# Reordering ScalarE's weight scalings and the head of a recurrence tile in a two-block transformer kernel

**Profiler page.** The page is one execution under the profiler, slowest core; times in us unless marked ns, Lnnn a source line. Parts: engine busy times, 40 slices in busy tenths (PEclk is TensorE's granted clock), DMA queues, the critical chain, the costliest instruction groups (busy, mean ns, idle before and its releaser), DMA issues.

```text
span 1588.1 us, 17891 instructions
## 1 busy us (share of the span) xinstructions
PE 1389.8 (88%) x6820; PEld 891.0 (56%) x6820; DVE 683.6 (43%) x1228; ACT 395.7 (25%) x632; POOL 107.3 (7%) x42
## 2 busy tenths in 40 slices
PE   5998877679977999999999999589978877699997
PEld 2444466568544444444444444277656546399985
DVE  3035566355454222223222222464355544477763
ACT  0111332321011222212212222245321102244443
POOL 0013223740000000000000000000000000000000
PEclk9999857779778999999999999779957989699999
DMA  8772121531280999999999998645340114145552
GB/s 310 229 235 82 37 84 56 186 129 54 97 336 0 366 422 420 409 416 421 413 414 419 419 410 333 224 155 176 88 76 1 55 71 141 53 146 187 184 194 86
DMA packets 95600, 338.70 MB, mean 213 GB/s; under 512 B 10088, under 2 KB 36361, under 8 KB 66746
## 3 DMA queue, kind: packets, MB, share of 16 engines
q1 hardware_dynamic: 84178, 319.08, 52.5%
q10 hardware_dynamic: 11113, 18.37, 4.2%
q0 software_dynamic: 256, 0.52, 0.1%
HBM read 332.94 MB, written 1.05 MB: 210 GB/s over the span
## 4 chain that ended last, share of the span: by engine, by line
PE 76%; DVE 14%; DMA 3%; ACT 3%; issue 2%; POOL 1%; ACTq 1%; DVEq 0%; POOLq 0%
PE bank L1699 15%; PE bank L1303 10%; PE bank L1715 7%; PE bank L1318 6%; PE bank L1319 6%; PE bank L1320 5%; PE bank L1662 2%; PE bank L1330 2%; PE bank L1663 2%; PE bank L1680 2%; PE bank L1682 2%; POOL ring L2092 1%; DMA ada_ring<-in_ada_w 1%; PE bank L1520 1%; DMA ring<-in_ada_w 1%
## 5 line engine op out<-in xcount | busy, mean ns | idle before, releaser
L1303 PE MATMUL bank<-ring,xT 128*128 128x512 f32 (+3 forms) x480 | 198.9, 571 | 7.0 <-DVE xT L2128 3.3
L1303 PEld LDWEIGHTS bank<-ring,xT 128*128 128x128 f32 x480 | 95.3, 216 | 100.1 <-issue 90.2
L1715 PE MATMUL bank<-dn,tmp 128*64 128x512 f32 x528 | 120.6, 598 | 0.0
L2651 DVE TENSOR_TENSOR xT<-bank,mod 128x512 fp32r<-128x512 f32 x66 | 45.7, 692 | 157.9 <-ACT mod L1050 150.6
L2644 DVE SCALAR_TENSOR_TENSOR tmp<-silu_c,rc,bank 128x256 f32<-128x256 f32 x33 | 22.6, 684 | 196.7 <-ACT silu_c L1037 191.4
L1318 PE MATMUL bank<-mod,w_high 128*128 128x256 f32 x352 | 99.3, 282 | 2.6 <-DVE xT L3046 2.6
L1319 PE MATMUL bank<-xT,w_high 128*128 128x256 f32 x352 | 99.2, 282 | 0.0
L1320 PE MATMUL bank<-mod,ring 128*128 128x256 f32 x352 | 98.8, 281 | 0.0
L3033 DVE TENSOR_TENSOR ring<-ring,w_high 128x1024 fp32r<-128x1024 f32 x66 | 77.8, 1222 | 22.0 <-ACT w_high L1244 20.2
L2092 POOL TENSOR_TENSOR ring<-ring 128x2048 f32<-128x2048 f32 x16 | 72.8, 4548 | 79.8 <-ACT ring L943 79.4
L1715 PEld LDWEIGHTS bank<-dn,tmp 128*64 128x64 f32 x528 | 35.0, 136 | 68.3 <-issue 68.3
(11 more groups left out here) (584 smaller groups left out, 2566.9 us busy)
## 6 DMA issues: line engine op xcount, KB each, us to landing
dn<-in_exp_w_down SPq DMA_DIRECT2D x66, 1024.0 KB, 10.3
ring<-in_exp_w_gate SPq DMA_DIRECT2D x34, 1024.0 KB, 9.2
ring<-in_exp_w_up SPq DMA_DIRECT2D x34, 1024.0 KB, 11.3
gu_odd<-in_exp_w_gate SPq DMA_DIRECT2D x32, 1024.0 KB, 9.9
gu_odd<-in_exp_w_up SPq DMA_DIRECT2D x32, 1024.0 KB, 11.9
ring<-in_w_ffn_in SPq DMA_DIRECT2D x22, 1024.0 KB, 5.1
ring<-in_ada_w SPq DMA_DIRECT2D x16, 1024.0 KB, 4.9
ring<-in_w_in SPq DMA_DIRECT2D x7, 2048.0 KB, 10.4
```

The costliest lines, as they stand in the source:

```text
L1303: mm = pe.matmul(bank[lin_bank(o)][:, 0:n], lhs(k, t), ring[:, j % RING, k * n:(k + 1) * n], start=(k == 0), stop=(k == kt - 1 and not bias))
L1715: mm = pe.matmul(bank[6 + h][CHUNKS[c], :], act_eT[:, 0, k, CHUNKS[c]], dn[:, 2 * parity + c, lo:lo + BANK], start=(k == 0), stop=(k == D_ ...
```

**Old kernel.**

| what | before |
|---|---|
| median of 3 runs | 1587.3 us (1585.27 to 1592.46) |
| the profiled execution's own time | 1589.89 us |
| its span, first to last instruction | 1588.1 us |
| TensorE busy, matmuls | 1389.8 us, 88% |
| VectorE, ScalarE, GpSimd busy | 683.6, 395.7, 107.3 us |
| mean granted TensorE clock | 0.896 |

**Reference program.**

```python
def wkv7_scan(r, w, k, v, a, b):              # 8 heads of 64
    def step(S, inp):
        r_t, w_t, k_t, v_t, a_t, b_t = inp
        Sa = jnp.einsum('bhij,bhj->bhi', S, a_t)
        S = S * w_t[:, :, None, :] + Sa[..., None] * b_t[:, :, None, :] + v_t[..., None] * k_t[:, :, None, :]
        return S, jnp.einsum('bhij,bhj->bhi', S, r_t)
```

**Change tried.** ScalarE scales six units ahead of the square root instead of two, eight instead of ten between it and the first u copy, and two instead of four behind the third copy of the first tile. The head of a tile gets another order: the matrices of both groups first; then the grams of heads 0, 2, 4, 6 (group 0), then a product of group 0's `amat` with the identity into bank 4; then the grams of heads 1, 3, 5, 7 and the same product for group 1. VectorE adds the identity to that product for `invT`; the copy of the identity and level 0's multiplication with it are left out, and the loop over levels begins at 1. TensorE waits for the last gram mask ahead of level 1.

```diff
@@ ScalarE
     act.activation(ws[:, 2, 0:4], bank[6 + SC_CUM[2] % 2][:, 0:4], ACT.Exp).then_inc(rw_exp, 1)
-    scale_late(2)
+    scale_late(6)
     rstd(fs[:, 6, 0:16], fs[:, 5, 0:16])
-    scale_late(LATE_UNITS - 6)
+    scale_late(LATE_UNITS - 8)
     for t in range(T):
...
         if t == 0:
-            scale_late(4)
+            scale_late(2)
@@ TensorE, head of tile t
-    for h in range(HEADS):
-        lo = HD * (h % 2)
-        tt = lambda i, n=1: tilT[lo:lo + HD, h // 2, i:i + n, :]
-        b = score_bank()
-        pe.matmul(b[:, 0:P], tt(BT_), tt(AT_), start=True, stop=True)
...
     for g in range(2):
         b = score_bank()
         for i in range(4):
...
         mm.then_inc(sc_mm, 1)
+    for g in range(2):
+        lo = HD * g
+        for pair in range(4):
+            tt = lambda i: tilT[lo:lo + HD, pair, i, :]
+            b = score_bank()
+            pe.matmul(b[:, 0:P], tt(BT_), tt(AT_), start=True, stop=True)
+            pe.matmul(b[:, P:2 * P], tt(BT_), tt(RT_), start=True, stop=True)
+            pe.matmul(b[:, 2 * P:3 * P], tt(KTT_), tt(AT_), start=True, stop=True)
+            pe.matmul(b[:, 3 * P:4 * P], tt(KTT_), tt(RT_), start=True, stop=True).then_inc(sc_mm, 1)
+        pe.wait_ge(wkv_w, LEVELS * t * 2 + g + 1)
+        for i in range(4):
+            mm = pe.matmul(bank[4 + g][:, i * P:(i + 1) * P], amat[:, 4 * g + i, :], cst["ident"][:, :],
+                           start=True, stop=True)
+        mm.then_inc(wkv_mm, 1)
...
-    for level in range(LEVELS):
-        for g in range(2 if level else 0):
+    pe.wait_ge(sc_evac, SC_GRAM + 11 * t + 10)
+    for level in range(1, LEVELS):
+        for g in range(2):
...
@@ VectorE, head of tile t
-    for h in range(HEADS):
-        n = base + h
+    for g in range(2):
+        hs = slice(4 * g, 4 * g + 4)
+        n = base + g
         dve.wait_ge(sc_mm, n + 1)
-        dve.tensor_tensor(gram[:, slot(h), :, :], four(bank[6 + n % 2]),
...
+        link(dve.tensor_tensor(amat[:, hs, :], four(bank[6 + n % 2]), level_mask(0), ALU.mult))
+        dve.sem_inc(sc_evac, 1)
+        link(dve.tensor_tensor(inv[:, hs, :], amat[:, hs, :], ident4, ALU.add))
+        dve.sem_inc(wkv_w, 1)
+    for g in range(2):
+        for h in range(4 * g, 4 * g + 4):
+            n = base + 2 + h
+            dve.wait_ge(sc_mm, n + 1)
+            dve.tensor_tensor(gram[:, h, :, :], four(bank[6 + n % 2]),
+                              cst["wkv_mask"][:, :].rearrange("p (i c) -> p i c", i=4), ALU.mult)\
+                .then_inc(sc_evac, 1)
+        dve.wait_ge(sc_evac, base + 2 + 4 * g + 4)
+        dve.wait_ge(wkv_mm, wkv_count(t, 0, g, 1))
+        link(dve.tensor_tensor(invT[:, 4 * g:4 * g + 4, :], four(bank[4 + g]), ident4, ALU.add))
+        dve.sem_inc(wkv_upd, 1)
-    for level in range(LEVELS):
+    for level in range(1, LEVELS):
         for g in range(2):
...
-            if level == 0:
-                n = base + HEADS + g
-                dve.wait_ge(sc_mm, n + 1)
-                link(dve.tensor_tensor(amat[:, hs, :], four(bank[6 + n % 2]), level_mask(0), ALU.mult))
-                dve.sem_inc(sc_evac, 1)
-                link(dve.tensor_tensor(inv[:, hs, :], amat[:, hs, :], ident4, ALU.add))
-                link(dve.tensor_copy(invT[:, hs, :], ident4))
-                dve.sem_inc(wkv_w, 1)
...
```

More of the change, by code:

```diff
@@ L1477, in _ @@
                 pe.wait_ge(tp_evac, TP_TIL + 4 * t + 4)
-                for h in range(HEADS):
-                    lo = HD * (h % 2)
-                    tt = lambda i, n=1: tilT[lo:lo + HD, h // 2, i:i + n, :]
-                    b = score_bank()
-                    pe.matmul(b[:, 0:P], tt(BT_), tt(AT_), start=True, stop=True)
-                    pe.matmul(b[:, P:2 * P], tt(BT_), tt(RT_), start=True, stop=True)
-                    pe.matmul(b[:, 2 * P:3 * P], tt(KTT_), tt(AT_), start=True, stop=True)
-                    pe.matmul(b[:, 3 * P:4 * P], tt(KTT_), tt(RT_), start=True, stop=True).then_inc(sc_mm, 1)
                 for g in range(2):
@@ L1508, in _ @@
                         step = (LEVELS * t + level) * 2 + g
-                        if t and 1 <= level <= N_ROWS // 2:
+                        if t and level <= N_ROWS // 2:
                             i = 2 * (level - 1) + g
@@ L1521, in _ @@
                                            start=True, stop=True)
-                        if 0 < level < LEVELS - 1:
+                        if level < LEVELS - 1:
                             for i, h in enumerate(slots):
@@ L2387, in _ @@
                 base = SC_GRAM + 11 * t
-                for h in range(HEADS):
-                    n = base + h
+                for g in range(2):
+                    hs = slice(4 * g, 4 * g + 4)
+                    n = base + g
                     dve.wait_ge(sc_mm, n + 1)
-                    dve.tensor_tensor(gram[:, slot(h), :, :], four(bank[6 + n % 2]),
-                                      cst["wkv_mask"][:, :].rearrange("p (i c) -> p i c", i=4), ALU.mult)\
-                        .then_inc(sc_evac, 1)
@@ L2395, in _ @@
+                for level in range(1, LEVELS):
                     for g in range(2):
                         hs = slice(4 * g, 4 * g + 4)
-                        if level == 0:
-                            n = base + HEADS + g
-                            dve.wait_ge(sc_mm, n + 1)
-                            link(dve.tensor_tensor(amat[:, hs, :], four(bank[6 + n % 2]), level_mask(0), ALU.mult))
-                            dve.sem_inc(sc_evac, 1)
-                            link(dve.tensor_tensor(inv[:, hs, :], amat[:, hs, :], ident4, ALU.add))
-                            link(dve.tensor_copy(invT[:, hs, :], ident4))
-                            dve.sem_inc(wkv_w, 1)
[L2405 to L2408, removed]
+                        dve.wait_ge(wkv_mm, wkv_count(t, level, g, 0))
+                        dve.tensor_tensor(amat[:, hs, :], four(bank[6 + g]), level_mask(level), ALU.mult)\
+                            .then_inc(wkv_w, 1)
```

**Predicted.** The bound was taken as the recurrence's chain of waits: the first u copy behind ScalarE's scalings, and the second tile's head. Terms -8.3 - 1.7 + 2.6 + 0.9 + 0.5 = -6.0 gave 1581.3 us, range 1573 to 1587.

**After the run.** Run time went down by 0.53%.

The changed kernel takes 1580.94 us (median of 12 runs, 1576.05 to 1587.1) against 1589.01 us (12 runs, 1579.65 to 1595.05) for the kernel before in the same comparison. The ratio is 0.9947, with a 95% interval from 0.9924 to 0.997: about 8.4 us less. (The ratios here come from the comparisons themselves and aren't quotients of the two medians.) The profiled execution took 1581.44 us (span 1579.6) against 1589.89 (1588.1).

What follows compares the result with a forecast made beforehand.

Steps and rivals of the forecast that it cites:

- ScalarE's order: Ahead of the second u product: scaling units earlier frees the first u copy, cutting 8.99 us of idling to 0.65, -8.3 us.
- the reserve: At the first u copy: with eight units behind the root, the copy is free with 3.2 us to spare.
- rival (3): ScalarE's eight-unit chain comes out longer than 44.9 us and half the u copy wait stays: 1585.4 us, 10%.
- First head: First tile, first matmul to level 1: a wait for GpSimd's add, then unpaired half-clock grams; +2.6 us.
- Pairing: Grams of even and odd heads overlap on two array halves; losing this costs 2.3 us by measurement, 6.8 by the skill's figure.
- the stretch behind gram 1: First head: seven grams and two identity products, TensorE-bound at half clock, 9 x 1.7 = 15.3 us.
- Second head: Second tile, first matmul to level 1: add held 2.2 us, then half clock; 21.2 instead of 20.33 us, +0.9.
- the wait of some 3 us: Second head: TensorE idles about 3 us before gram 1, after which the granted clock falls to half.
- rival (1): The clock stays full in the second head: -13.2 us in all, 1574.1 us, 25%.
- The second u product: L1554 in the first tile: starting after a busy TensorE, it takes 2.01 instead of 3.67 us, -1.7; nothing if the clock has fallen.
- Later clock: First products of level 1 in both tiles stay at half clock a little longer: +0.5 us, ends 0 and 3.
- Rival (4): Half clock lasts through everything behind the 64-row grams, notably level 1 of both tiles: +4.0 us, 1591.3 us, 10%.

Runs made afterwards that it cites:

- the repeat: The changed kernel, unaltered, measured and profiled again in later runs: 1583.3 us, ratio 0.9959 to the kernel before.
- E1: The kernel before with ScalarE's new order alone (6, 8, 2 units) and its old head: 1581.6 us, ratio 0.9965 to before.
- E2: The kernel before with the new head alone, ScalarE's old order (2, 10, 4 units): 1590.99 us, ratio 1.002 to before.
- E3: The changed kernel with grams in the order of heads 0 to 7, alternating halves of the array: 1577.91 us, ratio 0.9939 to before.
- E6: The changed kernel with alternating grams and both ScalarE holds (E3 and E4 together): 1579.12 us, ratio 0.9946 to before.
- E4: The changed kernel with two waits on ScalarE, keeping GpSimd's adds out of the opening of both heads: 1579.06 us, ratio 0.9944 to before.
- E7: The kernel before, old head, with ScalarE's units reordered and held off both heads: 1572.94 us, ratio 0.9919 to before.
- E5: The changed kernel with one more scaled unit ahead of the first u copy (6, 9, 1 units): 1582.37 us, one run.
- E8: E4 plus four thrown-away 128x512 products ahead of the second head, during waits for the transposes' copies: 1583.28 us, ratio 0.9968 to before.
- E9: E8 plus four more thrown-away products inside the second head, between its first grams: 1574.94 us, one run.

**Why the prediction was right, and where it was not.**

**The time was right:** 1580.94 us against 1581.3. But that closeness is in part luck. The kernel before came out at 1589.01 us, 1.7 above the three runs that the forecast started from, and the medians lie 8.1 us apart instead of 6.0; the two misses cancel. The steps hold less well too. The recurrence gave -3.9 us in the first pair of profiles and -3.5 in the repeat (166.8), where -6.0 was predicted; the two comparisons of medians give -8.4 us (1589.01 times the interval: 4.8 to 12.1 less) and -6.5 (3.8 to 9.1). In the profiles the difference comes from stretches that the change doesn't touch. In the other kernels the recurrence and the time by the ratio agree better: -6.3 and -5.6 us for E1, +4.8 and +3.2 for E2, -9.6 and -9.7 for E3, -9.7 and -8.6 for E6. For E4 they don't (-4.3, -8.9), and for E7 (-17.0, -12.9) only at the interval's end, 17.2 less. The plain medians differ from these by up to 3.7 us (-8.2 for E1, -16.6 for E7), so an agreement within 2 us is no proof. What shortens the rest of E4 and of the changed kernel's first profile I have not shown.

**ScalarE's order was right to the tenth.** The wait fell by 8.3 us as predicted, the root still waits for VectorE (9.68 us), and the reserve is 2.88 us instead of 3.2. E5 shows that it decides: one unit more and 3 us of the wait are back, as rival (3) would have had it.

**What that step missed is where the moved adds go.** I followed units 2 to 5 up to the square root and found nothing delayed. E1 shows what lay there: the old head's L2402 and L2403. In the changed kernel the new head had moved these out of the way, L2403 for good, so the sum didn't suffer. But the two parts are not independent, as I had costed them: in the recurrence ScalarE's order alone gives -6.3 us and the new head alone +4.8, together -1.5, and the changed kernel has -3.9. So the gain is ScalarE's order; put beside it, the new head avoids the collision and costs 2.4 us more than that saves. With the old head and holds on ScalarE the same idea gives -17.0 (E7).

**First head, +3.5 instead of +2.6.** The wait was right: the add is held 2.85 us (2.9 predicted), gram 1 starts 6.76 us into the head (6.9), and E4 without the hold gains 2.13 (2.2). Pairing is worth 1.83 us (E4 against E6); by the difference of 1.7 to 1.43 us per gram I had 2.3 for all eight (these figures give 2.2). The Trainium skill's page TensorEngine Tiling (Array Packing), Overview, states up to twice the speed for two halves. By its figure, as an estimate, it would have been 6.8, and the measurement is far below that. The mis-sized term is the stretch behind gram 1: nine times 1.7 is 15.3 us, and it took 16.41 (230.46 to 246.87). Grams in a row did take 1.70 (239.75 to 241.45), but an identity product took 2.00 (235.88 to 237.88) or 1.87 (245.00 to 246.87), and the gram behind one 1.87 (237.88 to 239.75).

**Second head, +1.25 instead of +0.9, partly by another route.** In the repeat each step came as predicted, an add of 3.00 us, 2.83 us of idling, and behind it the clock at 0.50, though the head took 22.4 us instead of 21.2. In the first profile the clock had fallen at 324.0, just ahead of the head (it was back only from 320.5 us), and the add was held by 0.6 us alone. The reason that I gave, that the wait of some 3 us brings the clock down, was therefore too narrow: E4, E5 and E8 have no held add and take 20 us as well, and E9 kept the clock only with extra products among the first grams. Which property of the new head lowers it stays open. The size at full clock, which rival (1) went by, was about right: 16.21 us less four products of 1.05 us is about 12 us in E9, where no add is held and the prediction had 11.5. My ground against that rival, two idle stretches of over 3 us, doesn't explain it: the clock fell in this head without any such stretch as well.

**The second u product, -1.1 instead of -1.7.** It ran at full clock only in its first part, and the clock was at 0.50 from 308 us; the way to the second head became 0.6 us longer. I had named nothing as the lower end for this case, and it came out between. **Later clock, +0.5:** -0.1 and +0.3, within the ends of 0 and 3 that I had given. Rival (4), half clock on and on, did not come: behind both heads level 1 brought the clock back.

**What to carry to other kernels.**

When an engine's work is moved to an earlier idle place, follow everything it triggers into that place: here the adds of another engine landed on the two operations they hold up, and cost 8.1 us in the first tile, as much as the move gained at the u copy, until these were apart (E1 against E7). A hold that takes the adds off one place must be followed in the same way (E4). Two edits made together should each be priced with the other absent: here ScalarE's order gives 6.3 us of the recurrence by itself and the new head costs 4.8 (E1, E2), and together they give 3.9. And the granted clock belongs into every comparison of a stage: E9's second head is 3.8 us shorter than E8's with four products more.

**What the runs showed of the hardware that was not expected.**

- An fp32 add or copy on VectorE that reads only SBUF and starts while a GpSimd add runs waits until that whole add is done, at whatever point of it it comes: 4.57 us instead of 0.69, 4.62 instead of 0.43 (E1), ending 0.55 and 0.27 us behind that add. A reduction that reads only SBUF was not held (0.69 us, 0.35 us into an add, in E6).
- TensorE's clock fell inside a head in which no idle stretch was longer than 0.52 us (E8; 0.28 in E4), and stayed at full through the same grams with products of 128 rows in those stretches (E9, one profile). It also stayed at 0.50 from 324.1 to 345.6 us in the changed kernel, with TensorE at work for 21.31 of the 21.50 us.
- Eight 64-row grams on alternating halves of the array were 1.83 us faster than in runs of four on one half, over a head of 21.03 us, at half the clock (E6, E4).
